# Seven of the 64 kept-back steps of a streaming encoder layer given to other products of the triangular-inverse stage

### What is the reference?

```python
qkv, a, b, z, q_s, k_s, v_s, q_x, gate_pre = split_in(x @ w_in[l])
...
a_mat = jnp.where(strict, jnp.einsum('nbhid,nbhjd->nbhij', kb, kc) * decay, 0.0) + jnp.eye(C, dtype=jnp.float32)
u = lax.linalg.triangular_solve(a_mat, vc * bc, left_side=True, lower=True, unit_diagonal=True)
w = lax.linalg.triangular_solve(a_mat, kb * jnp.exp(gc)[..., None], left_side=True, lower=True, unit_diagonal=True)
...
mk, mv = jnp.split(mem @ w, 2, axis=-1)        # mem_kv: 256 memory tokens
...
x = layer_norm(DN_ALPHA * x + merged @ w_o, ln1_g, ln1_b)
hidden = jnp.square(jax.nn.relu(x @ w_up))
return layer_norm(DN_ALPHA * x + hidden @ w_down, ln2_g, ln2_b)
```

### What was edited?

Only the table that gives steps to rounds differs. Rounds without an entry have no step, except sel, which has one each.

```diff
-FILL_FIRST = {..., "sel": {0: 5}, "xtr": {0: 2},
-              "y": {0: 4, 4: 4, 8: 3}, "x": {0: 2, 4: 2}, "xt": {4: 3},
+FILL_FIRST = {..., "sel": {0: 6}, "xtr": {0: 1},
+              "y": {0: 3, 2: 1, 4: 3, 6: 1, 8: 2, 10: 1}, "x": {0: 2, 4: 2}, "xt": {4: 2, 8: 1},
```

More of the change, by code:

```diff
@@ L192 @@
 FILL_EACH = {"sel": 1}
-FILL_FIRST = {"vtr": {0: 3, 1: 1, 2: 1, 3: 1, 4: 1}, "kk": {4: 2}, "sel": {0: 5}, "xtr": {0: 2},
-              "y": {0: 4, 4: 4, 8: 3}, "x": {0: 2, 4: 2}, "xt": {4: 3},
+FILL_FIRST = {"vtr": {0: 3, 1: 1, 2: 1, 3: 1, 4: 1}, "kk": {4: 2}, "sel": {0: 6}, "xtr": {0: 1},
+              "y": {0: 3, 2: 1, 4: 3, 6: 1, 8: 2, 10: 1}, "x": {0: 2, 4: 2}, "xt": {4: 2, 8: 1},
               "vn": {0: 1, 1: 2, 3: 2, 4: 2}, "ks": {0: 1, 2: 2, 3: 2}, "go": {3: 1}, "on": {0: 1, 4: 1}, "ds": {3: 1}}
```

### What does the profiler show before the change?

One profiled execution on the slowest core, in us unless ns is written; L12 is line 12 of the kernel. 1 busy time (PEld: TensorE's weight loads), 2 busy tenths in 40 slices (PEclk: granted clock), 3 DMA queues, 4 the chain that ended last, 5 costly groups with the idle time before them and its releaser, 6 DMA issues.

```text
span 1143.6 us, 17855 instructions
## 1 busy us (share of the span) xinstructions
PE 1117.9 (98%) x7121; PEld 1000.4 (87%) x7121; DVE 683.2 (60%) x1056; ACT 474.0 (41%) x896; POOL 169.3 (15%) x115
## 2 busy tenths in 40 slices
PE   8999998999999999999999999999999999999997
PEld 8999986676668888899999988998899899889975
DVE  3765667332376555477887555347684387349657
ACT  4443664314465554643433332332364146216520
POOL 3233314121442111321201002000000000000000
PEclk9999999999999999999999999999999999999999
DMA  6223242007263332141222440123212221322142
GB/s 233 75 75 107 88 105 23 19 1 219 72 217 107 111 137 70 64 148 56 93 75 93 171 143 1 56 73 116 73 54 90 93 88 61 113 72 75 56 129 93
DMA packets 55252, 106.90 MB, mean 93 GB/s; under 512 B 11102, under 2 KB 32134, under 8 KB 54022
## 3 DMA queue, kind: packets, MB, share of 16 engines
q1 hardware_dynamic: 55174, 105.81, 28.8%
HBM read 99.32 MB, written 7.40 MB: 93 GB/s over the span
## 4 chain that ended last, share of the span: by engine, by line
PE 81%; DVE 2%; ACT 1%; issue 1%; DVEq 0%
PE psum L1312 24%; PE psum L814 15%; PE psum L1431 13%; PE psum L1279 6%; PE psum L1296 4%; PE psum L954 3%; PE psum L933 3%; PE psum L912 2%; PE psum L1160 1%; PE psum L936 1%; PE psum L1139 1%; PE psum L1123 1%; PE psum L1178 1%; PE psum L960 1%; PE psum L1185 1%
## 5 line engine op out<-in xcount | busy, mean ns | idle before, releaser
L1312 PE MATMUL psum<-w_high,hid_low 128*128 128x512 f32 x280 | 109.0, 389 | 0.0
L1312 PE MATMUL psum<-w_low,hid_high 128*128 128x512 f32 x280 | 108.9, 389 | 0.0
L1312 PE MATMUL psum<-w_high,hid_high 128*128 128x512 f32 x280 | 108.9, 389 | 0.0
L1734 DVE TENSOR_TENSOR w_low<-raw,w_high 128x1024 fp32r<-128x1024 f32 (+2 forms) x44 | 56.3, 1280 | 80.7 <-ACT w_high L2448 80.3
L2448 ACT CAST w_high<-raw 128x1024 fp32r<-128x1024 f32 (+2 forms) x44 | 47.0, 1069 | 128.5 <-PE psum L1312 104.9
L814 PE MATMUL psum<-xa_high,wa_high 128*128 128x320 f32 x320 | 73.5, 311 | 1.8 <-DVE xa_low L1507 1.8
L814 PE MATMUL psum<-xa_high,wa_low 128*128 128x320 f32 x320 | 72.9, 309 | 0.0
L814 PE MATMUL psum<-xa_low,wa_high 128*128 128x320 f32 x320 | 72.8, 309 | 0.0
L1312 PEld LDWEIGHTS psum<-w_high,hid_low 128*128 128x128 f32 x280 | 52.6, 188 | 10.9
L1312 PEld LDWEIGHTS psum<-w_high,hid_high 128*128 128x128 f32 x280 | 52.6, 188 | 10.9
L1312 PEld LDWEIGHTS psum<-w_low,hid_high 128*128 128x128 f32 x280 | 52.6, 188 | 10.7
(11 more groups left out here) (449 smaller groups left out, 3044.8 us busy)
## 6 DMA issues: line engine op xcount, KB each, us to landing
raw<-w_tiles SPq DMA_DIRECT2D x60, 512.0 KB, 3.6
ring<-w_h SPq DMA_DIRECT2D x18, 512.0 KB, 3.7
ring<-w_piece SPq DMA_DIRECT2D x24, 256.0 KB, 2.8
gate_raw<-w_mix SPq DMA_DIRECT2D x12, 512.0 KB, 4.4
pair_raw<-w_tiles SPq DMA_DIRECT2D x12, 512.0 KB, 4.5
work<-cmkT SPq DMA_DIRECT2D x8, 512.0 KB, 4.7
work<-cmv SPq DMA_DIRECT2D x8, 512.0 KB, 5.7
raw<-w_mix SPq DMA_DIRECT2D x13, 256.0 KB, 2.9
```

The source lines that it names most:

```text
L1312: mm = pe.matmul(column_quads(ps[bank][:, :]), act[part][:, k, tok(t)], column_quads(weights[weight])[:, :, kk * P:(kk + 1) * P], start=st ...
L1734: dve.tensor_tensor(w_low[slot][:, 0:width], raw[slot][:, 0:width], w_high[slot][:, 0:width], ALU.subtract).then_inc(sem("low_out"), 1)
```

### What were the times without the change?

| | |
|---|---|
| median of 3 runs | 1146.54 us |
| the profiled execution's own time | 1145.39 us |
| its span | 1143.6 us |
| TensorE matmuls busy | 1117.9 us, 98% of the span |
| TensorE's share of the chain that ended last | 81% |
| TensorE matmuls busy, 195 to 218 us (selections) | 22.32 of 23.00 us |
| the same, 218 to 262 us (levels) | 43.02 of 44.00 us |
| the same, 262 to 300 us (scan) | 35.13 of 38.00 us |
| one projection step, start to start (192.21 to 193.29 us) | 1.08 us |
| granted clock, 160 to 345 us | 1.00 |

### Did it help?

About level: a run takes 0.44% more time than it did.

| | before | after |
|---|---|---|
| median, 6 runs each | 1146.59 us (1145.24 to 1150.13) | 1152.68 us (1150.65 to 1153.8) |
| ratio | | 1.0044, 95% interval 1.0029 to 1.006 |
| the profiled execution's own time | 1145.39 us | 1152.8 us |
| its span | 1143.6 us | 1151.0 us |
| TensorE busy, 195 to 218 us | 22.32 of 23.00 | 22.82 of 23.00 |

The kernel is slower by about 5 us (0.0044 of 1146.6, from 3.3 to 6.9 by the interval). The medians lie 6.1 us apart, the two profiled executions 7.4. The title says seven steps; the diff moves five, one each from xtr 0, y 0, y 4, y 8 and xt 4 to sel 0, y 2, y 6, y 10 and xt 8.

A forecast was written before the change was run, and what follows sets the result against it. The prediction took TensorE to bound the stage. About 0.2 us of gain stays and the first memory step starts about 2.3 us late, summed as +2.2 us on 1146.5: about 1148.7 us, range 1147.0 to 1150.7.

The forecast's parts named there:

- the small gain: Before the first selection: the sixth step (1.08 us) fills the 1.14 us wait for ScalarE; about 0.2 us stays after the transposes.
- The spreading over the first two levels: Inside the first two levels: there was no wait for a moved step to fill; no size given.
- where the moved step would land: Last level: the step at xt 8 stands behind the 0.98 us ScalarE wait, ending near 261.2, where both loads are issued.
- what the wait is for: Before the first memory step: in the kernel before, it began at 266.15, already 0.85 us late for the memory tokens' transfer.
- the landing: Memory tokens land near 268.5, while TensorE is ready near 265; the first memory step starts about 2.3 us late.
- the state's bytes ahead: Memory tokens' load: the whole 1 MB of state ahead, where some 0.75 MB had been moved, and about 1.0 us later: 1.9 us.
- the dip: Memory tokens' load: a start-up dip in the transfer goes away, taking about 0.5 us off the 1.9 us.
- nothing gives it back: Behind the first memory step: nothing looks able to give back the 2.3 us, since the scan's other waits hang on TensorE's chain.
- The way to the other side: Both loads share the engines well, tokens land near 265.5, the 0.2 us and 0.85 us wait come back: about 1145.8 us.

### Why was the prediction right about the sign and wrong about the size?

The prediction was 1148.7 us, 2.2 us above the kernel before, with a range to 1150.7; measured were 1152.68 us and a ratio of 1.0044, about 5 us.

**The main cause of the outcome.** The last kept-back projection step was moved behind the last level's y products. A 1 MB load of the streams' state waits for that step, and the 1 MB load of the memory tokens and the 0.25 MB load of the first memory weight stand behind it in the same queue. In the changed kernel TensorE therefore waits 6.15 us in front of the first memory step instead of 0.85, and then works at half clock. Two runs show it from both sides: moving that one step alone, in the kernel before, gave a ratio of 1.0063 (1.0046 to 1.008); the changed kernel with its steps untouched, but the tokens' load issued ahead of the wait for that step, gave 1.0006 (0.9996 to 1.0015). Setting the step back only part of the way is not enough: the changed kernel with that step ahead of y 10 still had 1.0032 (1.0018 to 1.0047). Its state's load went out 1.54 us later than in the kernel before, its tokens' load no later, and the first memory step began 2.40 us later.

**Right: the small gain.** The prediction let the extra step fill the 1.14 us wait in front of the first selection, and give all but 0.2 us back at the transposes that wait for VectorE. TensorE reached the first y product of the last level at 254.62 with two steps fewer before it (2.16 us), against 256.77, and the first selection had started 0.24 us later: 0.23 us gained. The spreading over the first two levels neither gained nor cost.

**Right: where the moved step would land.** It was said to stand behind the 0.98 us wait for ScalarE and not fill it, and to end near 261.2, with both loads issued there. The wait was 0.87 us, and the loads were issued at 261.65 and 262.04, with 0.24 us of that from the later start.

**Wrong: what the wait is for.** The prediction took the 0.85 us in front of the first memory step for lateness of the tokens, as the profile's bracket says. The landings show another load: the tokens were in at 265.24 and TensorE was free at 265.30, and the step began 0.09 us behind the landing of the first memory weight, as it did in every run. That does not spoil the sum, which starts from the step's measured 266.15, but it means that a third load, behind the tokens, has to be in as well.

**Wrong: the landing.** The step that failed is "They land near 268.5". The forecast had the tokens' load go out 1.0 us later, near 261.5, and added 1.9 us for the state's bytes ahead, less 0.5 us for a dip in the rate that would go away: 7.0 us from their issue to the first memory step, which took 5.61 us in the kernel before. Measured were an issue at 262.04, a landing of the tokens at 270.60 and of the weight at 271.26, and the step at 271.35: 9.31 us from issue to step. The 1.9 us themselves hold: 171 GB/s between 256 and 260.54 us are 0.78 MB of state moved before the tokens' issue. Of the 2.85 us that were missing,

- 0.5 us are the later issue (0.24 of it the later start);
- about 0.8 us are the dip. It did not go away. Both loads now start on an empty queue, and from 262 to 264 us only 143 GB/s were moved, which at 0.41 MB per us is a loss of 1.3 us. In the kernel before the tokens went into a running queue and lost 1.0 us by the same measure (335 GB/s between 260.54 and 266.15). These are estimates from the rates: 0.3 us more where the sum had 0.5 less. They agree with a run in which everything behind the first memory weight was held back, where the step came 7.77 us after the issue, 0.8 more than the 7.0;
- 1.5 us are what that held run saved. The sum had only counted bytes ahead of the tokens. But it is not that the transfers behind took an even share: fifteen of the sixteen parts in which the tokens' load is counted in were there at 269.13, against 269.03 in the held run, and one part came at 270.60 against 269.08. Two more executions with the same order of loads took 8.51 and 9.13 us, so this term is 0.7 to 1.5 us. Why one part is late stays open.

The Trainium skill, "DMA: Bandwidth & Descriptors", section "Queues, rings and completion order", says that each engine takes its descriptors in ring order but that completion is not first in, first out per issuing engine. This trace agrees: in the changed kernel a 64 KB store issued at 265.31 landed at 273.7, ahead of the second 1 MB half of the state, issued at 264.38 and landed at 275.8.

An easier reading was there: in the kernel before, the step began 9.2 us after the issue of the state's load. In the changed kernel, with the step at y 10, with the step alone at xt 8 and with TensorE kept busy it was 9.7, 10.0, 8.9 and 9.5 us. Applied to the forecast issue time, 261.2, it gives 270.4. It is an anchor and no law: the two issues lay 3.6 us apart in the kernel before and 0.4 in the changed one, and in the held run it was 8.2 us.

**Missing: the clock.** The prediction priced the wait as idle time only. Behind it the granted clock fell to 0.50 (1.2 GHz), and the stretch up to the next product of the scan's chain took 6.01 us instead of 3.61. With TensorE kept busy through the wait, the same stretch took 3.61 us at clock 1.00, so these 2.40 us are the clock's. The whole miss is then told: 2.2 us forecast, 2.85 for the landing and 2.40 for the clock are 7.45 us, and the spans of the two profiled executions differ by 7.4.

**Right: nothing gives it back.** The delay of 7.60 us at that product is still 7.4 us in the span. Against the 5 us (3.3 to 6.9, from the interval) over all runs, the two profiled executions lie far apart; the clock's fall behind a later wait, in some executions and not in others, is one possible source of such spread (1.53 us), and whether it is the whole of it stays open.

**The way to the other side.** The prediction named a time of 1145.8 us, if the tokens landed near 265.5. In the changed kernel they could not. With their load issued ahead of the wait for the last step they landed at 264.26 and the first weight at 265.18, and TensorE began at 265.27 without a wait. The kernel still was no faster than before (ratio 1.0006): the profiled execution, the slowest of ten, lost 1.42 us to a later memory weight, 1.11 us more in a wait for VectorE in front of the projections behind the scan, and 1.53 us to the clock behind that.

### What carries over to other kernels?

Before a piece of filler work is moved later, ask who waits for its end: here the filler's last step freed a buffer for a 1 MB load, and the data that the critical engine needed stood behind that load in the queue.

When a step needs several loads, look at the landing of each one. The profile named the tokens, and the load that came last was the weight behind them.

The landing of a load is better taken from a record of the same queue, with the loads that stand behind it, than from bytes over rate alone: the start on an empty queue and one late part cost 2.3 us more here than the bytes said.

A wait of several us on TensorE is to be priced with the slow clock behind it. Filling such a wait with products that nobody needs kept the clock there (2.40 us), and yet the kernel was not measurably faster.

### What did the runs show of the hardware?

In front of the first memory step the granted clock fell behind waits of 3.43, 3.49, 4.61, 5.35 and 6.15 us. The stretch from that step to the next product of the scan's chain takes 3.61 us at full clock; behind these waits it took 1.69, 1.67, 1.70, 2.62 and 2.40 us more. A longer wait did not always cost more.

Some 80 us later all kernels wait for VectorE in front of the projections behind the scan, and the stretch behind that wait takes 7.16 us at full clock. Behind a wait of 2.36 us it took 7.16 us in four profiled executions (the kernel before, the changed one, the changed one with the 48th step at y 10, and the kernel before with it at xt 8). It took 8.69 us, with the clock down, in two: the one with TensorE kept busy at the memory step (0.83 from 350 to 360 us), and the one with everything behind the first memory weight held back (0.80 over this stretch), whose wait was 2.37 us. Behind waits of 3.47 and 3.40 us it took 8.69 us as well; these were the run with the tokens' load ahead of the wait for the last step, and one that issued both loads late but the tokens first. So the same short wait leaves the clock up in one execution and not in another. An earlier fall does not spare the later one: in the held run the clock fell at both places. One profile of each does not tell what decides it.

The parts of a 1 MB load can come in far apart: all sixteen within 0.21 us in the kernel before, the last 1.5 us behind the fifteenth in the changed one.
